# The first token group's experts gathered row by row, the second group's in a pass over u and then a pass over v

## The diff under test

Blocks 0 and 1 (the whole first group) are now gathered, 256 slots, and blocks 2 to 5 are computed densely with 512 tokens at a time. The dense part goes over the table twice: first all 128 u tiles (the gelu results go to DRAM), then all 128 v tiles (they come back from DRAM). Gates are needed for four blocks only (128 steps), and only in the v pass, so no steps run ahead of the u pass. In the u pass GpSimd takes the tile remainders and issues the gathers; in the v pass VectorE takes the remainders and GpSimd only issues gathers. Slots start at tile 20 of the u pass: one per tile to tile 115, two per tile to tile 8 of the v pass, then one per tile to the end. A gather is issued two slots ahead.

```diff
-STAGE = 64
-PHASES = ((0, 1), (2, 3, 4))
-GATHERED = 5
...
+STAGE = 32
+QUARTERS = SEQS[1] // STAGE
+STEPS = SEQS[1] // 4
+SLOTS = 2 * P
+SEARCH_BODIES = 5
+CROWDED = 29
+AHEAD = 2
...
+        def slots_of(k):
+
+            if k < 4 * SEARCH_BODIES:
+                return ()
+            if k < 4 * CROWDED:
+                return (k - 4 * SEARCH_BODIES,)
+            j = 96 + 2 * (k - 4 * CROWDED)
+            return (j, j + 1) if k < P + 8 else (k,)
+
+        def steps_of(k):
+
+            if k < 4 * SEARCH_BODIES or k >= P - 4:
+                return ()
+            if k < 4 * CROWDED:
+                return (k - 4 * SEARCH_BODIES,)
+            return tuple(range(96 + 4 * (k - 4 * CROWDED), 100 + 4 * (k - 4 * CROWDED)))
+
+        def search_of(k):
+
+            if k < 4 * SEARCH_BODIES - 2:
+                return k // 2, (0, 1) if k % 2 == 0 else (2, 3)
+            if k < 4 * SEARCH_BODIES or k // 4 + 4 > 31:
+                return 0, ()
+            return k // 4 + 4, (k % 4,)
...
+            def store_act(k):
+
+                sp.wait_ge(gelu_done, k + 1)
+                sp.dma_start(act_dram[k], act_out[:, k % 4, :]).then_inc(act_stored[k % 4], 16)
...
+            def load_act(i, t):
+
+                after(sp, c_lo_ready, 4 * i + (t - 3))
+                after(sp, act_stored[t], 16 * i + 16)
+                sp.dma_start(act_in[:, t, :], act_dram[bass.ds(4 * i + t, 1)].rearrange("a p n -> (a p) n")
+                             ).then_inc(act_loaded[t], 16)
...
+            def score(k, t):
+
+                pe.wait_ge(lo_ready, k + 1)
+                after(pe, gelu_done, k - 1)
                 pairs = []
                 for c in range(KC):
...
+                    uh, ul = t_hi[:, t % 2, c * P:(c + 1) * P], t_lo[:, t % 2, c * P:(c + 1) * P]
+                    pairs += [(uh, n_hi[:, c, :]), (uh, n_lo[:, c, :]), (ul, n_hi[:, c, :])]
+                products(ps[:, t % 2, :], pairs, True, True).then_inc(tile_done, 1)
...
+            for k in range(P):
+                i, t = k // 4, k % 4
...
+                for s in steps_of(k):
+                    hot_keys(s)
+                for j in slots_of(k):
+                    if j == 0:
+                        dve.wait_ge(x_in, 32)
+                    use_slot(j)
+                m, parts = search_of(k)
+                for part in parts:
+                    search(False, m, P * (m // 8 % 2) + 16 * (m % 8), part)
...
+            def turn(i, t, half, static=None, last=False):
+
+                if static is not None:
+                    slots = slots_of(static)
+                    use_slot(slots[0])
+                else:
+                    dve.wait_ge(row_in[t], 16 * i + 16 * (P // 4 + 1))
+                    V.tensor_tensor_reduce(out=rows[:, t, 0:D], in0=rows[:, t, 0:D], in1=x_tok[:, 1, :], scale=1.0,
+                                           scalar=0.0, op0=ALU.mult, op1=ALU.add, accum_out=dot[:, t:t + 1]
+                                           ).then_inc(dotted, 1)
+                if not (last and t == 3):
+                    split_coef(4 * i + (t + 1), t + 1)
+                    dve.wait_ge(hi_ready, 4 * i + (P + t + 2))
+                    tt(t_lo[:, (t + 1) % 2, :], raw[:, (t + 1) % 4, :], t_hi[:, (t + 1) % 2, :].bitcast(F32),
+                       ALU.subtract).then_inc(lo_ready, 1)
...
+                    tt(c, c, gate_in[:, 1 - half if over else half, :, (t + 2) % 4, :], ALU.mult).then_inc(coef_ready, 1)
+                if static is None:
+                    dve.drain()
+                    row_add(4 * i + (P + t - 1), (t + 3) % 4, 1)
...
             def gather(j):
                 after(pool, row_used, j - 3)
                 G.indirect_dma_start(rows[:, j % 4, :], None, rows_in,
-                                     bass.IndirectOffsetOnAxis(ap=expert[:, j:j + 1], axis=0)
+                                     bass.IndirectOffsetOnAxis(ap=pick_e[:, j:j + 1], axis=0)
                                      ).then_inc(row_in[j % 4], 16)
...
+            lower_tile(0, 0)
             pool.wait_ge(expert_ready, 1)
...
+            for j in range(AHEAD):
                 gather(j)
...
+            for k in range(2 * P):
+                if k < P:
+                    lower_tile(k + 1, k + 1)
+                for j in slots_of(k):
+                    if j + AHEAD < SLOTS:
+                        gather(j + AHEAD)
```

More of the change, by code:

```diff
@@ L205, in whole @@
             return t.rearrange("p %s -> p (%s)" % (" ".join(names), " ".join(names)))
[L207 to L212, removed]
+        late = whole(staged[:])[:, 0:5 * D].rearrange("p (x n) -> p x n", x=5)
+        f_gf, f_gt2, f_x1a = late[:, 0, :], (late[:, 1, :], late[:, 2, :]), late[:, 3:5, :]
         dot, cf = small[:, 8:12], small[:, 12:16]
-        f_ya, f_x1a, f_x1b, f_yb = f_a[:, 0:2, :], f_a[:, 2:4, :], f_a, f_b[:, 0:3, :]
+        sums, var = fin[:, 0:6], fin[:, 8:14]
         ps = ctx.enter_context(nc.psum_tensor("ps", [P, 8, 512], F32))
@@ L413, in load_v @@
[L413 to L427, removed]
@@ L429, in step @@
-            def step(n, i, t, last=False):
-                if not last:
[L432 to L444, removed]
@@ new lines, in load_act @@
+            def load_act(i, t):
[3 more added lines that the diff above has]
+                             ).then_inc(act_loaded[t], 16)
+            for k in range(4):
+                load_tile(k)
+            for x in range(2):
+                load_scores(sp, False, x)
+            for x in range(2):
+                sp.dma_start(x_tok[:, x, :], xg_dram[x]).then_inc(x_in, 16)
@@ new lines, in _ @@
+            for k in range(P):
+                i, t = k // 4, k % 4
+                load_tile(k + 4)
+                if t == 0 and 0 < i < SEARCH_BODIES:
+                    load_scores(sp, False, 2 * i + 1)
+                if t == 2 and i < SEARCH_BODIES - 1:
+                    load_scores(sp, False, 2 * i + 2)
+                if t == 0 and SEARCH_BODIES <= i < 27:
+                    load_scores(sp, False, i + 5)
+                if k == P - 1:
+                    for half in range(2):
+                        sp.wait_ge(gates_stored[half], 16 * QUARTERS // 2)
+                    load_gates(0, 0)
+                    load_act(0, 0)
+                if k:
+                    store_act(k - 1)
@@ new lines, in _, with step @@
+            store_act(P - 1)
+            load_gates(1, 1)
+            for t in range(1, 4):
+                load_act(0, t)
+            sp.dma_start(f_gf, g_final).then_inc(fin_in, 16)
+            for x in range(2):
+                sp.dma_start(f_gt2[x], gt2_dram[x]).then_inc(fin_in, 16)
+                sp.dma_start(f_x1a[:, x, :], x1_dram[x]).then_inc(fin_in, 16)
+            def step(i, t, half, last=False):
+                if not last:
+                    K = 4 * i + (P + 4 + t)
+                    sp.wait_ge(lo_ready, K - 3)
+                    sp.dma_start(raw[:, t, :], table[bass.ds(4 * i + (t + 4), 1), :, D:2 * D].rearrange("a p n -> (a p) n")
+                                 ).then_inc(raw_in[t], 16)
+                    load_act(i + 1, t)
@@ L501, in _ @@
+            for i in range(4):
+                for t in range(4):
+                    step(i, t, i % 2)
+                load_gates(i + 2, i % 2)
+                if i == 0:
                     for j in range(4):
                         sp.dma_start(f_x1b[:, j, :], x1_dram[2 + j]).then_inc(x1b_in, 16)
-                    with sp.Fori(4, 31) as i:
-                        for t in range(4):
-                            step(n, i, t)
-                for t in range(4):
-                    step(n, 31, t, last=True)
@@ L508, in _ @@
-            for x, j in enumerate((3, 0, 1, 2)):
-                sp.wait_ge(y_final, 3 + x)
-                sp.dma_start(outs[1][0, j * P:(j + 1) * P, :], f_yb[:, j, :] if j < 3 else g_acc).then_inc(y_stored, 16)
-            sp.wait_ge(y_stored, 32 + 64)
+                if i == 2:
+                    sp.wait_ge(y_final, 1)
+                    sp.dma_start(outs[0][0, 0:P, :], g_acc[:, 0, :]).then_inc(y_stored, 16)
+            with sp.Fori(2, 15) as ii:
+                for half in range(2):
+                    i = 2 * ii + half
+                    for t in range(4):
+                        step(i, t, half)
+                    load_gates(i + 2, half)
@@ L514, in _ @@
+            for t in range(4):
+                step(30, t, 0)
+            sp.wait_ge(y_final, 2)
+            sp.dma_start(outs[0][0, P:2 * P, :], g_acc[:, 1, :]).then_inc(y_stored, 16)
+            for j in range(4):
+                sp.wait_ge(y_final, 3 + j)
+                sp.dma_start(outs[1][0, j * P:(j + 1) * P, :], f_yb[:, j, :]).then_inc(y_stored, 16)
+            sp.wait_ge(y_stored, 96)
         @block.tensor
@@ L920, in body @@
+            for stage in range(1, 4):
+                turn_block(stage)
+                c = SEARCH_BODIES + 8 * (stage - 1)
                 for t in range(4):
```

(218 more changed lines are left out.)

623 lines of the change are left out of this document (183 added, 440 removed).

## The program it belongs to

```python
best_s, best_j = lax.top_k(cand.reshape(TOKEN_CHUNK, PEER_HEADS, PEER_TOPK * PEER_TOPK), PEER_TOPK)
i1 = jnp.take_along_axis(top_i[:, :, 0], best_j // PEER_TOPK, axis=-1)
i2 = jnp.take_along_axis(top_i[:, :, 1], best_j % PEER_TOPK, axis=-1)
expert = i1 * PEER_KEYS + i2
g = jax.nn.softmax(best_s, axis=-1)
u = jnp.take(u_tab, expert, axis=0)
act = jax.nn.gelu(jnp.einsum('thkd,td->thk', u, xc), approximate=False) * g
vv = jnp.take(v_tab, expert, axis=0)
return jnp.einsum('thk,thkd->td', act, vv)
```

## The kernel as it stood

| | |
|---|---|
| Time, median of 3 runs | 3079.87 us (3077.87 to 3080.5) |
| Span of the profiled execution | 3077.8 us |
| Mean granted TensorE clock of that execution | 0.975 |
| Busy: PE / PEld / DVE / ACT / POOL | 2858.5 / 2437.2 / 2261.4 / 1405.4 / 686.4 us |
| Chain that ended last, by engine | PE 58%, DVE 22%, DVEq 6%, issue 6%, ACT 4%, DMA 3% |

### One profiled run, no edit

The page is one execution under the profiler, slowest core; times in us unless marked ns, Lnnn a source line. Parts: engine busy times, 40 slices in busy tenths (PEclk is TensorE's granted clock), DMA queues, the critical chain, the costliest instruction groups (busy, mean ns, idle before and its releaser), DMA issues.

```text
span 3077.8 us, 48017 instructions
## 1 busy us (share of the span) xinstructions
PE 2858.5 (93%) x15047; PEld 2437.2 (79%) x15047; DVE 2261.4 (73%) x4114; ACT 1405.4 (46%) x2697; POOL 686.4 (22%) x408
## 2 busy tenths in 40 slices
PE   5979889998997879999999999999999999999997
PEld 4758756655665768989888888889999999999996
DVE  5869226755877588889999999786777777767776
ACT  2231234442123594456666666644444444444443
POOL 1013035221232004433333333411111111111110
PEclk9999999999998999999999999999999999999999
DMA  7547522121233338656566566698777777777773
GB/s 282 208 178 297 213 84 79 59 79 57 95 135 122 139 146 299 220 183 223 194 228 235 176 235 237 211 387 311 283 276 272 276 277 277 275 272 284 276 269 119
DMA packets 227751, 651.74 MB, mean 212 GB/s; under 512 B 15328, under 2 KB 132448, under 8 KB 202464
## 3 DMA queue, kind: packets, MB, share of 16 engines
q1 hardware_dynamic: 188960, 447.47, 41.6%
q0 software_dynamic: 19200, 136.32, 12.0%
q10 hardware_dynamic: 19520, 67.11, 5.6%
HBM read 591.60 MB, written 59.24 MB: 211 GB/s over the span
## 4 chain that ended last, share of the span: by engine, by line
PE 58%; DVE 22%; DVEq 6%; issue 6%; ACT 4%; DMA 3%; POOL 1%; ACTq 0%; PEldq 0%; SPq 0%; PEld 0%
PE ps L858 39%; PE ps L549 6%; PE ps L534 4%; DVE arena L1517 3%; DVE u_lo L1823 2%; PE ps L561 2%; DMA arena<-in_weights 1%; DVE cand L1497 1%; DVE bestf L1478 1%; DVE hot L1802 1%; DMA ring<-in_weights 1%; ACT hot2g L1273 1%; DVE c_lo L1850 1%; DVEq L1496 1%; DVE hot L1805 1%
## 5 line engine op out<-in xcount | busy, mean ns | idle before, releaser
L858 PE MATMUL ps<-h_b,u_hi 128*128 128x384 f32 x2048 | 523.1, 336 | 2.6 <-DVE u_lo L1823 2.6
L858 PE MATMUL ps<-v_hi,c_hi 128*128 128x512 f32 x1280 | 503.0, 393 | 5.6 <-POOL v_lo L2108 3.8
L858 PE MATMUL ps<-v_lo,c_hi 128*128 128x512 f32 x1280 | 502.8, 393 | 0.0
L858 PE MATMUL ps<-v_hi,c_lo 128*128 128x512 f32 x1280 | 501.5, 392 | 0.0
L2108 POOL TENSOR_TENSOR v_lo<-raw_v,v_hi 128x1024 fp32r<-128x1024 f32 x128 | 319.3, 2495 | 647.6 <-ACT v_hi L1250 647.6
L858 PE MATMUL ps<-h_a,u_hi 128*128 128x256 f32 x2048 | 383.3, 288 | 6.0 <-DVE u_lo L1823 6.0
L858 PEld LDWEIGHTS ps<-h_b,u_hi 128*128 128x128 f32 x2048 | 373.9, 188 | 12.8 <-DVE u_lo L1823 3.0
L1261 ACT CAST c_hi<-coef 128x256 fp32r<-128x256 f32 (+1 forms) x256 | 117.9, 460 | 582.3 <-PE ps L858 315.8
L858 PE MATMUL ps<-h_b,u_lo 128*128 128x384 f32 x1024 | 344.5, 336 | 0.0
L2043 POOL TENSOR_TENSOR w_lo<-ring,w_hi 128x1024 fp32r<-128x1024 f32 x76 | 188.8, 2490 | 666.4 <-ACT w_hi L998 560.9
L2113 POOL DMA_INDIRECT staged<-in_rows,sel_t x128 | 129.9, 1015 | 909.9 <-DVE hot2g L1889 884.4
(11 more groups left out here) (208 smaller groups left out, 5180.7 us busy)
## 6 DMA issues: line engine op xcount, KB each, us to landing
raw_u<-in_table SPq DMA_DIRECT2D x256, 512.0 KB, 5.2
raw_v<-in_table SPq DMA_DIRECT2D x256, 512.0 KB, 4.0
ring<-in_weights SPq DMA_DIRECT2D x44, 2048.0 KB, 8.1
gate_scratch<-staged ACTq DMA_DIRECT2D x8, 4096.0 KB, 13.4
arena<-in_weights ACTq DMA_DIRECT2D x24, 1024.0 KB, 9.5
gate_in<-gate_scratch SPq DMA_DIRECT2D x64, 384.0 KB, 5.5
gate_in<-gate_scratch SPq DMA_DIRECT2D x64, 256.0 KB, 4.3
gate_scratch<-staged ACTq DMA_DIRECT2D x2, 3840.0 KB, 16.9
```

The costliest lines, as they stand in the source:

```text
L858: last = mm(out, a, b_, start=start and x == 0, stop=stop and x == len(pairs) - 1, skip_group_check=True)
```

## Timing with the edit

The kernel now needs 7.3% less time.

The changed kernel takes 2,855.22 us, the median of 4 runs (2,853.56 to 2,860.28), against 3,080.18 us before: a ratio of 0.9274, 95% interval 0.9261 to 0.9287. The profiled execution spans 2,858.4 us, and TensorE is busy for 2,500.3 us of it (2,858.5 before).

A forecast was written before the change was run, and what follows sets the result against it. The prediction took mostly VectorE to set the end once TensorE's dense work shrank: 1,044 + 8 to start + 895 (u pass) + 796 (v pass) + 25 (tail) = 2,768 us. It predicted 2,765 us, range 2,680 to 2,880.

The forecast's parts named there:

- until the first dense product: Start of the kernel, ahead of the u pass: 1,044 us plus 8 to start.
- u pass, 20 tiles without slots: First u tiles: 20 tiles of search at 5.75 us each, 115 us.
- u pass, 96 tiles with a step and a slot: 92 tiles with step, slot and a quarter search, 7.0 us each with some waiting, 644; four at 6 us, 24.
- u pass, 8 crowded tiles: Eight u tiles with four steps and two slots each, 11 us a tile, 88 us.
- u pass, last 4 tiles: Four more tiles at the end of the u pass, 24 us together.
- v pass: Second dense pass: 6.1 us for 120 tiles and 8 us for the first eight, about 796 us.
- tail: After the v pass, at the end of the kernel: 25 us.
- That VectorE would set the pace of the u pass: u pass: VectorE's steps, slots and searches, not TensorE's about 5.5 us a tile, mostly set the time, 895 us together.
- the search's length, 11.3 us: VectorE, u pass: a whole search takes about 11.3 us, its many operations added up.
- That the transfers would set the pace of the v pass: v pass: 2.1 MB a tile takes 5.8 us at full DMA share, against VectorE's 5.2 us plus waits.
- That late gathers could make it slower: Gathers issued two slots ahead come late on crowded DMA engines, 236 tiles at 8.4 us: about 3,140 us; slower by over 0.2%, 0.06.

## Review

### Why the prediction came out as it did

The time fell from 3,080 to 2,855 us, and the cause is that the dense work on TensorE shrank: four blocks of tokens in place of five, and 128 steps of gates in place of 160, none of them ahead of the first pass. TensorE's busy time fell by 358 us, from 2,858.5 to 2,500.3. The time fell by less, 225 us, because VectorE and not TensorE set the pace of most of the u pass: it stood still behind GpSimd's arithmetic and waited for ScalarE. With GpSimd's arithmetic cut short and ScalarE's order changed, both in that pass alone, the kernel took 2,669.5 us. Before the change TensorE had set the pace of the dense work: it was busy for 814 of the 836 us of phase A and for 1,058 of the 1,062 of phase B. By the traces, gate steps ahead of the dense work and phases A and B ran from 1044 to 3059 us, 2,015 us; the two new passes run from 1054 to 2834 us, 1,781 us. The start is 10 us later and the tail 5 us longer, which leaves the 219 us by which the two spans differ. The sum forecast 2,765 us, 90 less than measured, from larger errors of opposite sign. (A step is the gates of four tokens, a slot one gathered expert row for each of 128 tokens; a crowded tile has four steps and two slots.)

| term | forecast, us | measured, us |
|---|---|---|
| until the first dense product | 1,052 | 1,054 |
| u pass, 20 tiles without slots | 115 | 113 |
| u pass, 96 tiles with a step and a slot | 668 | 774 |
| u pass, 8 crowded tiles | 88 | 115 |
| u pass, last 4 tiles | 24 | 28 |
| between the passes | 0 | 24 |
| v pass | 796 | 726 |
| tail | 25 | 24 |

That 2,855 us lies inside the forecast's range, 2,680 to 2,880, is in part luck: with the v pass at its forecast 796 us the kernel would have taken about 2,928 us by this table, outside the range.

**That VectorE would set the pace of the u pass: right in part, and mis-sized by 135 us.** The forecast took 7.0 us for a tile with a step, a slot and a quarter of a search; it took 774 / 96 = 8.07. VectorE's own operations had their forecast lengths (1.22 for a dot, 1.29 for a row add, 0.68 and 0.74 for the two keys). What was missing is what holds it up:

- *Standing still behind GpSimd.* An addition over 256 columns took 2.62 us and a copy of 16 columns 2.13 us, ending with GpSimd's 2.55 us remainder of the same moment. With that remainder cut to 64 of 1,024 columns, and nothing else touched, they took 0.54 and 0.28 us, the u pass 903 us in place of 1,030, and the kernel 2,725.6 us; VectorE's busy time in that pass, which counts standing still, fell by 141 us. Not every operation stretched: a MAX8 over 128 columns stayed at 0.29 us, also where it ran during a remainder. Having one input did not by itself spare an operation: the copy has one, and so has a conversion of 32 columns, at 0.71 us against 0.18 when VectorE made the remainders itself. The Trainium skill, "SBUF — State Buffer", section "Who interferes with whom", says that a VectorE instruction with two SBUF inputs contends with a GpSimd instruction that reads SBUF, that copies in the two-port mode do so too, and that the one issued second stands still until the first has ended. The traces agree, with 2.62 against 0.42 us for the addition and 2.13 against 0.17 for the copy when VectorE made the remainders itself; that the copy ran in that mode no run shows.
- *Waiting for ScalarE.* The row add waited 0.61 us a tile, because ScalarE made the slot's coefficient behind four one-hot rows (1.28 us) and a gate copy (0.56 us). The forecast had some 0.2 us of waiting. With the coefficient made first, the kernel took 2,770.0 us; with that and the short remainder, 2,669.5 us, 56 below the short remainder alone, and TensorE was busy for 826 of the u pass's 846 us. So without the two losses TensorE, not VectorE, sets the pace of that pass.

How the loss behind GpSimd had shown itself before was easy to pass over: in phase A, where GpSimd makes the remainders of the v tiles (in phase B VectorE makes them), small operations of the search were also long (a conversion of 32 columns took 1.44 us, a product 1.59), and the forecast took the search's length, 11.3 us, as a property of the search. It belongs to the schedule: when VectorE made the remainders itself, the same operations added up to about 9.1 us. So the forecast's 895 us held some 50 us of this loss without naming it, 2.2 us in each of 23 searches. In the changed kernel ScalarE's rounding follows the coefficient, GpSimd's remainder follows the rounding, and each remainder met the end of the row add and the operation behind it.

**That the transfers would set the pace of the v pass: wrong, and 70 us too long.** The forecast took 6.1 us for most tiles, from 5.8 us of transfers at a full share of the DMA engines. TensorE set the pace: 707 of 726 us busy, 24 products of 512 columns in 5.45 us, as the 0.45 ns a column of phase B gave. The transfers kept up at 376 GB/s, above the 363 worked out from 283 GB/s at a share of 0.78. VectorE needed its forecast 5.2 us a tile and fitted.

**That late gathers could make it slower: this did not come about in the v pass.** The forecast put this at about 3,140 us; its own terms (236 tiles at 8.4 us) add up to about 3,174. A gather landed in 9.2 us in the v pass in place of 5.7, and with two in flight ahead VectorE waited 19 us for rows in 600. Only between the passes did gathers come late, as told below.

**That VectorE rather than GpSimd makes the v pass's remainders is worth 66 us.** With GpSimd making them the kernel took 2,921.3 us: VectorE lost 1.2 us of work a tile, but its dot went from 1.22 to 3.18 us while GpSimd's 3.3 us remainder ran, and the v pass went from 726 to 793 us. With VectorE making those of the u pass as well, the kernel took 2,883.8 us: 156 us of added work cost 38 us in that pass, since the standing still went away: VectorE was busy for 874 us of the pass in either kernel.

**The joint between the passes was left out.** TensorE had no work for 24 us, from 2083.9 to 2107.9. By the chain of waits, VectorE first waited for gathers of the last u tiles (13.6 us in all, for gathers that took 11.4 and 10.6 us), then for the first gelu results to come back from DRAM (10.3 us, for a load of 12.9). No run was made on it.

By the traces the early gate steps that are gone lasted 104 us, and the dense phases A and B 1,911 us against 1,781 for the two passes. No run tried either alone, so how the 225 us divide between them is not shown.

### What to carry to other kernels

When work moves to GpSimd to relieve VectorE, price it by what VectorE's two-input operations, copies and conversions lose while it runs, not by GpSimd's own time: here 2.5 to 3.3 us of GpSimd arithmetic cost VectorE 1.0 to 2.0 us a tile, about as much as doing the work (1.22 us) itself. Small operations with long means in a table can be a sign of such a wait; look at the timeline for what ends with them. And where an engine serves the one that sets the pace, let it serve first: the order of ScalarE's work alone was worth 85 us, and 56 us with the other loss already gone.

### What was not expected of the hardware

The DMA engines carried 376 GB/s over 726 us, at a share of 1.01, gathers among them, with TensorE's granted clock at 0.99 and hardly a wait. And the same remainder took GpSimd 2.55 us in the u pass (the median) but 3.31 us in the v pass when it made them there, where nearly every operation of VectorE has two inputs. That fits a standing still that goes both ways: in that timeline a remainder starts 0.2 us behind the start of a row add of 1.28 us. No run tried it by itself.
